# Latent attention's key and value weights in the place of the gated attention's values, and two groups of work planned later

## The edit

`wkv` gets the last two chunks of `VT` as its place (a gap keeps all other addresses as they were). Its load has a signal of its own and is issued as soon as the gated attention's last output matmuls are done, some 40 us (planned) ahead of the load of `wq`, which stays where it was; key projections wait for the one signal, query projections for the other. The load of `wkv` must follow those matmuls, as they read `VT`. In the plan, the second half of the values of heads 1 to 3 moves from 6.9 to 9.0 us of its slot, and the levels 0 to 6 of the second pair of heads move from 112 + 6.4 lv to 114 + 6.2 lv, which is 2.0 us later for level 0 and 0.8 us later for level 6.

```diff
             with ExitStack() as c:
                 self.wq = sb(c, "wq", [P, 2, 768])
-                self.wkv = sb(c, "wkv", [P, S])
+                sb(c, "gap0", [P, S])
+
+                self.wkv = self.VT[:, 6:8, :].rearrange("p a b -> p (a b)")
...
-        ML_W, ML_ROPE = signal("mla_weights_loaded"), signal("mla_rope_loaded")
+        ML_W, ML_WKV, ML_ROPE = signal("mla_query_loaded"), signal("mla_key_value_loaded"), signal("mla_rope_loaded")
...
         def level_at(l, pr, lv):
 
             if pr:
-                return gla_at(l, 0) + (100 if lv == 7 else 112 + 6.4 * lv)
+                return gla_at(l, 0) + (100 if lv == 7 else 114 + 6.2 * lv)
...
                 for g4 in range(2):
-                    heads["v", h] = [put(1, "values", g4, time(3, 6.8 + 0.1 * g4), head=h, after=tkv[g4])]
+                    heads["v", h] = [put(1, "values", g4, time(3, 6.8 + 2.2 * g4), head=h, after=tkv[g4])]
...
         def mla_sp(sp, l):
+            yield out_at(l, 1) + 18
+            sp.wait_ge(*GL_PE["out", l, 1, 1, 1])
+            sp.dma_start(m.wkv[:, :], D["w_kv_up"][l]).then_inc(*ML_WKV.next(l, by=16))
             yield mixer_at(l) - 0.5
             sp.wait_ge(*W_MM[TILE_OF["win", l, 3][0]])
             sp.dma_start(m.wq[:, :, :], D["w_q_up"][l]).then_inc(*ML_W.next(l, by=16))
-            sp.dma_start(m.wkv[:, :], D["w_kv_up"][l]).then_inc(*ML_W.next(l, by=16))
...
                     pe.wait_ge(*unit_done(l, u.after))
-                    pe.wait_ge(*ML_W[l])
+                    pe.wait_ge(*(ML_WKV if len(u.w) == 1 else ML_W)[l])
```

## The program it belongs to

```python
proj = h @ w_in
g_q, g_k, g_v, g_o, g_a, m_q, m_kv, m_kpe = split_cols(proj, IN_SIZES)
...
o = gla_chunked(q, k, v, log_a)
o = rms_norm(o, gla_out_norm) * jax.nn.silu(g_o.reshape(B, S, GLA_HEADS, GLA_DV).astype(jnp.float32))
gla_out = o.reshape(B, S, D_GLA).astype(h.dtype)

qh = (rms_norm(m_q, q_a_norm) @ w_q_up).reshape(B, S, MLA_HEADS, MLA_NOPE + MLA_ROPE)
q_nope, q_pe = qh[..., :MLA_NOPE], qh[..., MLA_NOPE:]
q_nope = rms_norm(q_nope, q_norm_nope)
q_pe = apply_rope(rms_norm(q_pe, q_norm_rope), cos[:, :, None, :], sin[:, :, None, :])
kv = (rms_norm(m_kv, kv_a_norm) @ w_kv_up).reshape(B, S, MLA_HEADS, MLA_NOPE + MLA_V)
k_nope, mv = kv[..., :MLA_NOPE], kv[..., MLA_NOPE:]
k_nope = rms_norm(k_nope, k_norm_nope)
k_pe = apply_rope(rms_norm(m_kpe, k_norm_rope), cos, sin)
mla_out = mla_attention(q_nope, q_pe, k_nope, k_pe, mv).reshape(B, S, D_MLA)

mixed = jnp.concatenate([gla_out, mla_out.astype(gla_out.dtype)], axis=-1)
return mixed @ w_out
```

## The kernel as it stood

| | us or share |
|---|---|
| time before, median of 3 runs | 4261.57 (4260.4 to 4269.15) |
| profiled execution: its time, its span | 4263.63, 4261.8 |
| TensorE (PE) busy | 4111.9 us, 96% |
| VectorE (DVE) busy | 2182.2 us, 51% |
| ScalarE (ACT) busy | 1454.2 us, 34% |
| mean granted TensorE clock | 0.984 |

### Its profile

One profiled execution on the slowest core, in us unless ns is written; L12 is line 12 of the kernel. 1 busy time (PEld: TensorE's weight loads), 2 busy tenths in 40 slices (PEclk: granted clock), 3 DMA queues, 4 the chain that ended last, 5 costly groups with the idle time before them and its releaser, 6 DMA issues. The chain is left out here.

```text
span 4261.8 us, 47241 instructions
## 1 busy us (share of the span) xinstructions
PE 4111.9 (96%) x18882; PEld 3121.9 (73%) x18882; DVE 2182.2 (51%) x3323; ACT 1454.2 (34%) x2365; POOL 100.0 (2%) x154
## 2 busy tenths in 40 slices
PE   8999999999999999999999999989999999999997
PEld 5777655788888877655688888867777777887785
DVE  7776555634343365455633333363454463546656
ACT  4433544312122233445321121233434343324433
POOL 2100000000000000000000000000000000000000
PEclk8999999999999999999999999999999999999998
DMA  6533200233331110200122222121111111116541
GB/s 235 178 98 119 74 6 20 65 96 98 95 98 55 55 65 30 87 15 16 30 74 66 73 74 59 46 83 46 45 43 43 45 45 57 47 52 215 182 169 55
DMA packets 93858, 325.32 MB, mean 76 GB/s; under 512 B 10376, under 2 KB 11432, under 8 KB 92490
## 3 DMA queue, kind: packets, MB, share of 16 engines
q1 hardware_dynamic: 75066, 250.48, 18.0%
q0 software_dynamic: 18576, 71.84, 5.4%
HBM read 287.67 MB, written 34.60 MB: 76 GB/s over the span
## 5 line engine op out<-in xcount | busy, mean ns | idle before, releaser
L1088 PE MATMUL PS<-hi,WH 128*128 128x512 f32 x1440 | 568.2, 395 | 29.9 <-issue 13.4
L1088 PE MATMUL PS<-hi,WL 128*128 128x512 f32 x1440 | 567.7, 394 | 0.0
L1088 PE MATMUL PS<-lo,WH 128*128 128x512 f32 x1440 | 564.4, 392 | 0.0
L564 ACT ACTIVATE WH<-raw 128x1024 fp32r<-128x1024 f32 x304 | 319.7, 1052 | 677.5 <-PE PS L1088 504.9
L1070 PE MATMUL PS<-hi,WH 128*128 128x512 f32 x1248 | 527.4, 423 | 1.1 <-ACT vf L1166 1.1
L1070 PE MATMUL PS<-hi,WL 128*128 128x512 f32 x1248 | 493.9, 396 | 0.0
L1070 PE MATMUL PS<-lo,WH 128*128 128x512 f32 x1248 | 491.7, 394 | 0.0
L574 DVE TENSOR_TENSOR WL<-raw,WH 128x1024 fp32r<-128x1024 f32 x264 | 323.0, 1223 | 149.2 <-ACT WH L564 149.1
L1088 PE MATMUL PS<-ah,WL 128*128 128x512 f32 x1008 | 395.6, 392 | 0.0
L1088 PE MATMUL PS<-ah,WH 128*128 128x512 f32 x1008 | 394.9, 392 | 0.0
L1088 PE MATMUL PS<-al,WH 128*128 128x512 f32 x1008 | 393.3, 390 | 0.0
(11 more groups left out here) (453 smaller groups left out, 6428.7 us busy)
## 6 DMA issues: line engine op xcount, KB each, us to landing
adab<-in_w_ada POOLq DMA_DIRECT2D x120, 512.0 KB, 4.6
raw<-in_win SPq DMA_DIRECT2D x104, 512.0 KB, 3.6
raw<-in_up SPq DMA_DIRECT2D x64, 512.0 KB, 3.6
raw<-in_down SPq DMA_DIRECT2D x64, 512.0 KB, 3.6
raw<-in_dft SPq DMA_DIRECT2D x24, 512.0 KB, 4.0
sp_x<-X SPq DMA_DIRECT2D x24, 512.0 KB, 5.2
X<-sp_x SPq DMA_DIRECT2D x24, 512.0 KB, 4.2
raw<-in_wout SPq DMA_DIRECT2D x24, 512.0 KB, 3.7
```

The costliest lines, as they stand in the source:

```text
L564: act.activation(WH[:, j % 2, :], raw[:, j % 2, :], ACT.Copy).then_inc(*W_HI.next(j))
L1088: mm = pe.matmul(bank[b + hf], w[:, k, :], r[:, k, HALF[hf]], start=k == 0 and w is wh and r is hi, stop=k == 7 and w is wl)
```

## On the chip

The kernel needs nearly the same time, 0.12% less.

| | before | after |
|---|---|---|
| median of 22 runs each, us | 4263.94 (4258.4 to 4271.09) | 4257.97 (4251.64 to 4262.41) |
| span of the profiled execution, us | 4261.8 | 4257.2 |
| TensorE busy, us | 4111.9 | 4106.6 |
| mean granted clock | 0.984 | 0.986 |

The ratio is 0.9988, 95% interval 0.9983 to 0.9994: the change made the kernel faster by 5.1 us (2.6 to 7.2), a third of the 15 us that were forecast.

A forecast was written before the change was run, and what follows sets the result against it. The prediction took TensorE, busy in 96% of the span, as the bound, with its waits lost. Weights 9, values 4.5 and levels 1.5 summed to 15 us, so 4246.5 us, range 4238 to 4256, faster 0.77.

The forecast's parts named there:

- The weights: First key projection, both layers: the 8.4 us wait for wkv mostly goes and the clock is kept, together 9 us.
- The levels: Second pair's levels: moving level 0 by 2 us shortens TensorE's 11.2 us of waits for level products, 1.5 us net.
- strongest way to the other side: Retimed levels and rotary chain stall VectorE's and ScalarE's queues, waits drop the clock: 15 us eaten plus 2; slower 0.05.
- The values: Second half of a head's values, planned 2.2 us later: most of 9.1 us of eviction waits goes, 4.5 us net.
- The clock: Behind the shortened wkv wait the granted clock should be kept instead of falling to 0.50: 3.5 us in both layers.

## Afterwards

### Why the gain was a third of the forecast

The forecast was 4246.5 us (4238 to 4256), from three terms: 9 us won by the earlier load of the key and value weights, 4.5 by the values, 1.5 by the levels. The kernel came to 4257.97 us, 5.1 us (2.6 to 7.2) below the kernel before. The direction was right and the size was not.

**Main cause: the early load gains what was forecast or more, and the later plan of the levels gives a good part of it back.** With the load alone moved, the kernel was 12.4 us faster (ratio 0.9971, 0.9960 to 0.9982). With the levels alone planned later it was 4.7 us slower (1.0011, 1.0002 to 1.0020). With the full change, but VectorE's and ScalarE's work for level 0 kept at its old planned time, it was 11.9 us faster (0.9972, 0.9960 to 0.9983). So moving that one level's work back in the queues of VectorE and ScalarE wins back what the later plan cost, and that kernel, at 4249.44 us, lies in the forecast range. It isn't the whole cause of the longer waits, as is shown below under the levels.

**The weights: right, in part by luck.** The step was that the wait of 8.4 us for the DMA would not go altogether, as VectorE ends the second half of mkv 2.8 us before the load had landed, leaving some 1.5 us of waiting in each layer, and that the granted clock would no longer fall to 0.50 behind it. The first projection after starts at 474.19, 0.10 us behind VectorE's end of mkv at 474.09, with 1.58 us of waiting left, and the granted clock of the stretch behind is 1.00. Traced at the same instructions, the stage got 5.3 us shorter in layer 0 and 4.2 in layer 1, 9.5 together against 9 forecast: 5.2 us of waits (5.4 forecast) and 4.3 us of other time (3.5 forecast for the clock), while the mean clock of the stage rose from 0.82 in layer 0 and 0.90 in layer 1 to 1.00. In all three kernels traced with the early load, and in both layers, the clock stayed at 1.00 through this stage. The reason given for that, the length of the wait, doesn't hold elsewhere in the same kernels (see the clock below).

**The levels: wrong in sign, -1.5 us forecast, +4.7 measured.** This is the step that failed most. TensorE's waits for level products were to get shorter and grew from 11.2 to 15.6 us. Two things are in the 4.4 us: level 0 waits 1.4 us more (3.98 to 4.04 us in layer 0, 1.98 to 3.33 in layer 1), and levels 3, 5 and 6 wait 3.0 us more than levels 2 and 6 did before. These are the waits of TensorE behind level 0 in layer 0, first of the kernel before (levels 2 and 6), then of the kernel after (levels 3, 5 and 6):

```profile
363.89 1.11 PE L1458 MATMUL PS<-X 64*128 64x64 f32 x16 [0.36 <-DVE X L1370]
398.26 3.68 PE L1458 MATMUL PS<-X 64*128 64x64 f32 x32 [2.10 <-DVE X L1370]
...
376.26 1.11 PE L1460 MATMUL PS<-X 64*128 64x64 f32 x16 [0.90 <-DVE X L1372]
394.31 1.11 PE L1460 MATMUL PS<-X 64*128 64x64 f32 x16 [1.65 <-DVE X L1372]
403.45 1.44 PE L1460 MATMUL PS<-X 64*128 64x64 f32 x16 [2.00 <-DVE X L1372]
```

Of level 0 the forecast knew that VectorE would now make the last gate's two products first, and still booked the wait as shorter. It compared planned times, where the levels move by 2.0 us. Planned times only set the order, and what stands in the two orders has to be counted in durations. The VectorE timeline of the kernel before, in layer 1 (start, duration, instruction, idle before it):

```profile
1666.63 1.22 DVE L1360 TENSOR_TENSOR X<-X 128x1024 f32<-128x1024 f32 x1
...
1669.89 0.75 DVE L1534 SCALAR_TENSOR_TENSOR QK<-QK,vecs,X 128x512 f32<-128x512 f32 x1
1670.68 0.69 DVE L1537 TENSOR_TENSOR QK<-QK,vf 128x512 f32<-128x512 f32 x1
1671.29 0.68 DVE L1369 TENSOR_TENSOR X<-QK,X 128x512 f32<-128x512 f32 x1
1671.89 0.68 DVE L1370 TENSOR_TENSOR X<-QK,X 128x512 f32<-128x512 f32 x1
1672.49 0.74 DVE L1534 SCALAR_TENSOR_TENSOR QK<-QK,vecs,X 128x512 f32<-128x512 f32 x1
```

and of the kernel after:

```profile
1670.91 0.69 DVE L1522 SCALAR_TENSOR_TENSOR X<-vf,X 128x512 f32<-128x512 f32 x1 [1.61 <-ACT X L1582]
1671.63 0.69 DVE L1525 SCALAR_TENSOR_TENSOR X<-X 128x512 f32<-128x512 f32 x1
1672.24 1.22 DVE L1362 TENSOR_TENSOR X<-X 128x1024 f32<-128x1024 f32 x1
1673.38 0.75 DVE L1536 SCALAR_TENSOR_TENSOR QK<-QK,vecs,X 128x512 f32<-128x512 f32 x1
1674.16 0.69 DVE L1539 TENSOR_TENSOR QK<-QK,vf 128x512 f32<-128x512 f32 x1
1675.20 0.75 DVE L1536 SCALAR_TENSOR_TENSOR QK<-QK,vecs,X 128x512 f32<-128x512 f32 x1 [0.35 <-ACT X L1590]
1675.98 0.69 DVE L1539 TENSOR_TENSOR QK<-QK,vf 128x512 f32<-128x512 f32 x1
1676.59 0.68 DVE L1371 TENSOR_TENSOR X<-QK,X 128x512 f32<-128x512 f32 x1
1677.19 0.68 DVE L1372 TENSOR_TENSOR X<-QK,X 128x512 f32<-128x512 f32 x1
```

L1369 and L1370 (after: L1371 and L1372) are level 0's product, L1360 (L1362) its offset, L1534 and L1537 (L1536 and L1539) a gate's two products. The offset now stands behind the last L1522 and L1525 pair, so VectorE idles 1.61 us ahead of them, and the second gate stands ahead of the product. With the 2.6 us taken off by which all of the kernel after ran later there, the product starts at 1673.99 against 1671.29: 2.7 us later. On TensorE six rows of large matmuls more (33, not 27) stand ahead of level 0, about 0.23 us each, 1.4 us. 2.7 - 1.4 = 1.3 us more of waiting, and the wait grew from 1.98 to 3.33 us. With the product back in front it was 0.60 us, which is 1.98 - 1.4. In layer 0 the product stands behind the same gate, but comes only 1.4 us later, as much as TensorE's order moved, and the wait stays as it was.

Level 5 shows the same thing. VectorE's updates of the gated attention's state (L1392) stood behind level 5's product and now stand ahead of it in layer 0; the product ends later than TensorE needs it, and a wait of 1.65 us appears where there was none:

```profile
391.48 1.45 DVE L1392 SCALAR_TENSOR_TENSOR st<-st,el,PS 64x128 f32<-64x128 f32 x4
392.96 0.69 DVE L1371 TENSOR_TENSOR X<-QK,X 128x512 f32<-128x512 f32 x1
393.57 0.68 DVE L1372 TENSOR_TENSOR X<-QK,X 128x512 f32<-128x512 f32 x1
```

Levels 3 and 6 were not taken apart. The waits of levels 3, 5 and 6 are also there in the kernel with level 0's product back; it gets its time back at level 0 alone, which waits 2.8 us less than before over both layers. That accounts for 4.2 us of waits less than in the full change; the two kernels' times lie 6.8 us apart, and whether the rest is clock isn't shown. The forecast's strongest way to the other side, that the retimed levels stall the in-order queues, is what happened here, at 4.7 us and not at the 17 it was priced at.

**The values: mis-sized, 4.5 us forecast, at most 1.1 in waits.** The forecast took most of 9.1 us of waits away by a later slot for the second half of a head's values, which waits until the first half is copied out of PSUM. In four of six cases TensorE has nothing planned inside that slot, its order did not change at all, and the four waits of 1.5 us stayed. In the other two the rotation product moved in between and waits 0.97 us for VectorE, where the second half had waited 1.51 us. With this part alone the ratio was 0.9998 (0.9989 to 1.0007), not to be told from 1.

**The clock: a rule read from too few rows.** The forecast said that a wait of 1.98 us keeps the clock and one of 3.98 us halves it, by the duration of the 16 matmuls right behind each. The row right behind was not far enough to look. In the kernel before the clock fell 2 us behind that 1.98 us wait; with the weights alone moved, the same wait of 1.98 us at the same instruction had a whole clock behind it. The same stretch of both, from the table by windows (third column from the right is the clock), the kernel before first, then the one with the weights alone moved, which runs some 5 us earlier there:

```profile
1676.00:1680.00 4.00, 4.00 (x15) 3.20 (x14) 1.58 (x3) 0.28 (x1) 0.00 (x0) 0.50 0.34 131
1680.00:1684.00 4.00, 4.00 (x26) 3.17 (x26) 3.62 (x5) 0.00 (x0) 0.00 (x0) 0.79 0.00 0
```

```profile
1672.00:1676.00 4.00, 4.00 (x33) 3.31 (x33) 3.84 (x7) 0.00 (x0) 0.00 (x0) 1.00 0.46 131
1676.00:1680.00 4.00, 4.00 (x33) 3.15 (x32) 1.90 (x5) 0.49 (x2) 0.00 (x0) 1.00 0.02 4
```

That kernel is 3.1 us further ahead behind this stretch than ahead of it, with no instruction moved. With level 0's product back, a wait of 1.99 us in layer 0 had 0.50 behind it for over 12 us. A shorter wait doesn't protect either: with the weights alone moved, the mean clock right behind a wait of 0.96 us was 0.75 (1716 to 1720 us). So a wait of 1 to 2 us costs its own length and, in some executions, more; it was 3.1 us more here. The three terms measured alone (12.4, 0.9 and -4.7) sum to 8.6 us faster, the full change measured 5.1 (2.6 to 7.2); each has an interval of about 4 us to either side, and whether the parts add up any closer stays open.

The Trainium skill, "TensorE: Matmul & The Clock Gate", section "A second HAM failure mode: psum-queue depth-cycling", tells of a kernel whose short idle times between groups of matmuls made the clock go to and fro, with the median matmul at the fast clock and the loss between the groups. This case's traces agree on the median: the median large matmul takes 0.39 us in all of them, and stretches at 0.50 lie scattered, most of them behind waits of about 1 to 4 us. The loss here is in the matmuls too: in the stretch at 0.50 of the kernel before a large matmul takes 0.63 us.

### What to carry to other kernels

When a planned time moves, print the order of each in-order engine before and after and sum the durations that now stand ahead of producer and consumer; the plan's own microseconds say nothing. A slot moved over a gap in which the engine has no other work changes nothing. To shift a consumer later, try leaving its producer where it is: the same levels plan cost 4.7 us when producers and consumers moved together, and nothing that could be measured when level 0's producer stayed. Then look at each wait and not at their sum: 3.0 us of new waits at later levels were still there under an unchanged total. And where a wait is removed, look for the producer that ends next: here it left 1.58 of 4.31 us.

### What the runs showed of the hardware that was not expected

The granted clock behind one and the same wait differs between executions. Level 0 of layer 1 waited 1.98 us in the kernel before, with a clock of 0.50 behind it (1676 to 1680 us), and 1.98 us with the weights alone moved, with 1.00 (1668 to 1680 us). The second half of head 1's values in layer 1 waited 1.51 us in the kernel before, and the eight matmuls behind it took 1.89 us; the first eight had taken 1.16:

```profile
1907.47 1.16 PE L1743 MATMUL PS<-wkv,mkv 128*128 128x128 f32 x8
1910.14 1.89 PE L1743 MATMUL PS<-wkv,mkv 128*128 128x128 f32 x8 [1.51 <-ACT vt L1794]
```

With the weights alone moved, in the same order, the clock stayed at 1.00 there, and the kernel came out of the stretch 2.9 us further ahead. Differences of 1 to 3 us between two single traces are of this size, which is why the parts had to be timed over many runs.
